# Last tiles of the output projection rearranged, 104-column expert operands, and experts chosen by eight-maxima instructions

## The chip, the core and the metric

The kernel runs on one core of one Trainium2 chip. The metric is the device time of one launch in microseconds (us). The kernel before takes 936.5 us, the median of three runs between 936.16 and 936.84. PE is the matrix engine, PEld its loads of the stationary operand, DVE the vector engine, ACT the scalar engine, POOL the general engine and SP the engine that issues most transfers.

## The reference, cut to what matters

```python
x = x + merged @ p['w_out']                                   # output projection, residual
x = x + hier_moe(rmsnorm(x, p['g_ffn']), ...)                 # 1024 + 32 rows of 1024
def hier_moe(h, ...):
    lg = hf @ w_rg + b_rg                                     # 4 group logits
    g_top = argmax(lg)
    le = (hf @ w_re + b_re).reshape(-1, 4, 8)                 # 32 expert logits
    top_v, top_i = top_k(le[g_top], 2)                        # two experts of that group
    ...
    y += (silu(hf @ w_gate[e]) * (hf @ w_up[e]) * weight) @ w_down[e]    # 32 experts, width 256
```

Everything ahead of this (input projection, pooling branch, convolution branch, gates) is the same in both kernels.

## The kernel before

The 1056 rows are 8 tiles of 128 rows and a last one of 32 (`LAST`), the decode rows. A product in full precision is made of three passes in fp32r: each operand is split into a high and a low part, and hi x hi, lo x hi and hi x lo are added up in PSUM.

**Input side (0 to 456 us).** `product` (L1773) multiplies 128-column weight panels with the normalised rows, 352 at a time; DVE runs the convolution taps beside it.

**Output projection (456 to 577 us).** `out_part` (L1961) makes 18 pieces, n = 0 to 17: half h = n div 9 of the 1024 columns, row tile t = n mod 9. One piece is 8 chunks x 3 terms = 24 matmuls of 512 columns. The stationary operand is 128 columns of `hT` in which the parts of the merged rows lie; for the last tile 32 of them are rows, and the rest of the product is not used. DVE adds the residual (`x1`, L1545) when a piece is done. In the second half PE interleaves, with the pieces, the transposes of the tile before (`h2_turn`, L1902, which wait for that add) and its router logits (`logits`, L1915).

**Norm of the second half.** ACT takes squares and the root, DVE the reciprocal (`root2`) and then the scaled rows `h2_tile` (L1455), which SP stores to `H2` in memory; the tile of 32 rows is instead multiplied on POOL (L768) and scaled on ACT (L1027).

**Router.** `choose(q)` works on two batches of tiles, 0 to 5 and 6 to 8, all on DVE: the group of the greatest logit (first of equals), the 8 expert logits of that group, the first and second maximum by a compare, a numbering and a minimum each, then the one-hot rows `Ek`, their sum `A` in bf16, and two products with the row numbers, `slot_rows`. Most steps wait for the one before (`chain`). PE's `ranks` (L1931, L1933) counts the rows of each expert, DVE's `place` (L1534 to L1538) makes from this the one-hot slots `where`, and PE's `find` (L1945) turns them into a list of 104 row numbers for each expert. `keep_running` (L1796) are matmuls whose result nobody reads; each call of it makes two instructions.

**Experts (598 to 903 us).** 32 steps. POOL gathers 104 rows (`X`), PE transposes them (`x_turn`, L2010), ACT and DVE split them into `XT`, `XT_hi` and `XT_lo`, whose 128-column rows are filled up with zeros once; PE makes gate and up (`step`, L2049 and L2056: 2 + 21 instructions of 512 columns), transposes the result (L2018) and makes the down product of the expert before (`down`, L2033, 12 matmuls). SP loads 3 MB of weights for each step into four buffers in turn (L651); a load waits until the step that used the buffer is over, and the load for the fifth expert also for the first gather. ACT (L1032, L1071) and DVE (L1597, L1631) split the weights. The order of every engine's work is written out by hand.

**Tail (903 to 935 us).** The expert rows come back, are weighted and added, and the last norm is made.

Of the kernel before, what the change touches and what calls it, by code (L numbers as in the profile page):

```python
# [15 lines left out]
P = 128  # L16
# [20 lines left out]
G = 4  # L37
# [21 lines left out]
def build(nc, I, O):  # L59
    with ExitStack() as ctx:  # L60
# [35 lines left out]
        m_parts_end = hT[:, 2 * KD * FULL:2 * HT].rearrange("p (a k c) -> p a k c", a=2, k=KD)  # L96
# [88 lines left out]
        io_e = const("io_e", [P, E])  # L185
# [7 lines left out]
        zero_b = const("zero_b", [P, 4 * GE], BF16)  # L193
        slot_i = const("slot_i", [P, CAP], I32)
        valid = const("valid", [P, 1])
        assert cur[0] <= r_wo + 4096
        N9 = [P, TILES]
        m1 = const("m1", N9, start=r_s + 8192)
        m2 = const("m2", N9)
        nmax = const("nmax", [P, 1])  # L200
# [4 lines left out]
        og = const("og", [P, WIDE, G])  # L205
        gm = const("gm", [P, 2, WIDE])
        gsel = const("gsel", [P, 2, WIDE])
        les = const("les", [P, WIDE, E])
        te = const("te", [P, WIDE, E])
        oe = const("oe", [P, 2, WIDE, E])  # L210
        oes = const("oes", [P, WIDE, E])
# [146 lines left out]
        s_h2cD = sem("s_h2cD")  # L358
        s_ek = sem("s_ek")
        s_lo = sem("s_lo")  # L360
        s_np = sem("s_np")
# [190 lines left out]
        PREP = 10  # L552
# [4 lines left out]
        def _(sp):  # L557
# [66 lines left out]
            def h2_store(t):  # L624
                n = P if t < TILES - 1 else LAST
                if t < TILES - 1:
                    sp.wait_ge(s_h2, t + 1)
                else:
                    sp.wait_ge(s_h2e, 1)
                sp.dma_start(H2[t * P:t * P + n, :], h2[0:n, t % 2, :]).then_inc(s_h2st[t % 2], 16)  # L630
# [88 lines left out]
        def _(pool):  # L719
# [27 lines left out]
            pool.memset(zero_b[:], 0.0)  # L747
            pool.iota(row_i[:], pattern=[[-P, TILES]], base=int(TOP), channel_multiplier=0)
            pool.iota(part_i[:], pattern=[[0, 1]], base=0, channel_multiplier=-1)
# [8 lines left out]
            pool.tensor_scalar(io_e[:], io[:, 0:E], 1.0, -2.0 * E, ALU.mult, ALU.add)  # L758
            link(pool.tensor_scalar(valid[:], row_lo[:], -float(LAST), None, ALU.is_gt))
# [3 lines left out]
            pool.wait_ge(s_rc, 16 * 6)  # L763
            pool.wait_ge(s_h2st[0], 16 * (TILES // 2))
            for h in range(2):
                pool.wait_ge(s_res, (h + 1) * TILES)
                cols = slice(h * 512, (h + 1) * 512)
                pool.tensor_tensor(h2[0:LAST, 0, :].rearrange("r (c p) -> r p c", c=KD)[:, h * 64:(h + 1) * 64, :],  # L768
                                   x1[0:LAST, TILES - 1, cols].rearrange("r (p c) -> r p c", c=KD),
                                   g_ffn_b[0:LAST, cols].rearrange("r (p c) -> r p c", c=KD), ALU.mult).then_inc(s_xg8, 1)  # L770
            pool.wait_ge(s_o, 2 * TILES)
            pool.memset(X[:], 0.0).then_inc(s_ct, 1)

# [48 lines left out]
        def _(act):  # L822
# [183 lines left out]

            def rows_low(q):
# [17 lines left out]
            act.wait_ge(s_xg8, 2)  # L1025
            act.wait_ge(s_rs2, TILES)
            act.activation(h2[0:LAST, 0, :], h2[0:LAST, 0, :], ACT.Copy, scale=rstd[0:LAST, TILES - 1:TILES]).then_inc(s_h2e, 1)  # L1027
# [114 lines left out]
        def _(dve):  # L1142
# [336 lines left out]
            def choose(q):  # L1479
# [4 lines left out]
                ogb, oesb, lesb = og[:, 0:nb, :], oes[:, 0:nb, :], les[:, 0:nb, :]  # L1484

                def first_max(vals, best, eq, least, n, pick=None):

                    chain(dve.tensor_reduce(best, vals, AX.X, ALU.max))
                    chain(dve.tensor_tensor(eq, vals, b3(best, n), ALU.is_equal))
                    chain(dve.scalar_tensor_tensor(out=eq, in0=eq, scalar=-2.0 * n,  # L1490
                                                   in1=io[:, 0:n].unsqueeze(1).to_broadcast((P, nb, n)),
                                                   op0=ALU.mult, op1=ALU.add))
                    chain(dve.tensor_reduce(least, eq, AX.X, ALU.min))
                    if pick is not None:
                        chain(dve.tensor_tensor(pick, eq, b3(least, n), ALU.is_equal))

                def in_group(part, out):
                    return dve.tensor_tensor(out.rearrange("p t (g e) -> p t g e", g=G),
                                             ogb.unsqueeze(3).to_broadcast((P, nb, G, E)),
                                             part.unsqueeze(2).to_broadcast((P, nb, G, E)), ALU.mult)  # L1500

                top = [gm[:, k, 0:nb] for k in range(2)]
                first_max(lg, gmax[:, lo:hi], tg[:, 0:nb, :], top[0], G, ogb)
                if hi == TILES:
                    chain(dve.tensor_tensor(og[:, nb - 1, :], og[:, nb - 1, :], valid[:].to_broadcast((P, G)), ALU.mult))
                picked = tmp[:, 0, 0:nb, :].rearrange("p t (g e) -> p t g e", g=G)
# [11 lines left out]
                for k in range(2):  # L1518
                    in_group(oe[:, k, 0:nb, :], Ek[:, k, lo:hi, :]).then_inc(s_ek, 1)
# [20 lines left out]
            for n in range(2 * TILES):  # L1540
# [13 lines left out]
                if h == 1:  # L1554
# [5 lines left out]
                    if t == EARLY + 1:  # L1560
                        place(0)
# [587 lines left out]
```

## Time and profile before

| | us |
|---|---|
| median of three runs | 936.5 |
| profiled execution, its own time | 937.19 |
| its span, first to last instruction | 935.4 |
| input side | 0 to 456 |
| output projection | 456 to 577 |
| router after the last piece, up to the first expert | 577 to 598 |
| experts | 598 to 903 |
| tail | 903 to 935 |

The profiled execution lies 0.7 us above the median, and 1.8 us of its time are outside the span. PE is busy 916.6 us of the span, DVE 697.5, ACT 444.2, POOL 84.5. The stages are cut at the first matmul of a line or, for the end of the experts, at the last of the down products.

### The profile page before, as it was taken

Reading aid. Unit: us, or ns where it says so; the run is one execution under the profiler, and the core shown is the slowest. Engines: PE = TensorE matmul, PEld = TensorE weight load, DVE = VectorE, ACT = ScalarE, POOL = GpSimd, SP = SyncE. Lnnn points to the kernel's source line nnn. Section 1 sums busy time; section 2 is a strip of 40 time slices with the busy share of each in tenths; the row PEclk is TensorE's granted clock in tenths of the full one; section 3 lists DMA queues with packets and bytes.
Section 4 is the critical chain, followed back from the end, with each engine's and each line's share of the span. In section 5 each row is a group of like instructions: output and inputs, shape, how many; then the busy total and the mean of one; then the engine's idle time right before and its main releaser. Section 6 shows DMA issues by size and latency. Waiting matters only on the chain.

```text
span 935.4 us, 13521 instructions
## 1 busy us (share of the span) xinstructions
PE 916.6 (98%) x5006; PEld 812.7 (87%) x5006; DVE 697.5 (75%) x956; ACT 444.2 (47%) x705; POOL 84.5 (9%) x110
## 2 busy tenths in 40 slices
PE   8999999999999999999999999999999999999995
PEld 6999999999999999999988888777777878787862
DVE  5648797777887877537731338799898989898977
ACT  6612211221111128932400334478778787878755
POOL 0000000010000000000000002321212122222110
PEclk9999999999999999999999999999999999999999
DMA  9020111111111310112511675599999999999978
GB/s 302 15 68 23 46 46 46 40 37 46 52 39 45 91 45 26 34 34 90 165 57 44 219 261 184 209 331 370 356 380 363 387 368 377 375 381 371 365 240 348
DMA packets 75147, 170.14 MB, mean 182 GB/s; under 512 B 11067, under 2 KB 48459, under 8 KB 62801
## 3 DMA queue, kind: packets, MB, share of 16 engines
q1 hardware_dynamic: 65873, 152.05, 45.9%
q0 software_dynamic: 9216, 17.32, 5.8%
q8 instruction: 36, 0.59, 0.3%
q14 instruction: 22, 0.18, 0.1%
HBM read 156.83 MB, written 22.47 MB: 192 GB/s over the span
## 4 chain that ended last, share of the span: by engine, by line
PE 90%; DVE 5%; DMA 2%; issue 2%; ACT 1%; SPq 0%; POOLq 0%; DVEq 0%; ACTq 0%
PE ps L1773 44%; PE ps L2056 16%; PE ps L1961 10%; PE ps L2033 9%; PE ps L2049 3%; PE ps L2010 2%; PE ps L1915 1%; PE ps L2018 1%; DVE x L1735 1%; DMA xs<-in_x_prompt 1%; DVE hT L1147 1%; PE ps L1796 1%; PE ps L1851 1%; PE ps L1902 1%; DMA yy<-YK 1%
## 5 line engine op out<-in xcount | busy, mean ns | idle before, releaser
L1773 PE MATMUL ps<-hT,w_hi 128*128 128x352 f32 x1344 | 328.6, 326 | 0.8 <-DVE hT L1147 0.8
L1773 PEld LDWEIGHTS ps<-hT,w_hi 128*128 128x128 f32 x1344 | 235.1, 188 | 1.9 <-DVE hT L1147 1.2
L1773 PE MATMUL ps<-hT,w_lo 128*128 128x352 f32 x672 | 218.0, 324 | 0.0
L1221 DVE SCALAR_TENSOR_TENSOR C<-V,w_dw,C 128x1086 f32<-128x1086 f32 x120 | 154.8, 1344 | 0.3
L1597 DVE TENSOR_TENSOR wgu_lo<-wgu,wgu_hi 128x1024 fp32r<-128x1024 f32 (+1 forms) x128 | 133.7, 1086 | 1.5 <-ACT wgu_hi L1032 1.3
L1773 PEld LDWEIGHTS ps<-hT,w_lo 128*128 128x128 f32 x672 | 125.9, 187 | 0.0
L1032 ACT ACTIVATE wgu_hi<-wgu 128x1024 fp32r<-128x1024 f32 x124 | 114.5, 955 | 8.4 <-PE ps L2056 4.8
L2056 PE MATMUL ps<-wgu_hi,XT_hi 128*128 128x512 f32 x224 | 100.0, 447 | 0.0
L1631 DVE TENSOR_TENSOR wdn_lo<-wdn,wdn_hi 128x1024 fp32r<-128x1024 f32 x62 | 73.2, 1222 | 26.9 <-ACT wdn_hi L1071 26.9
L1961 PE MATMUL ps<-wo_hi,hT 128*128 128x512 f32 x288 | 91.6, 399 | 0.0
L2056 PE MATMUL ps<-wgu_lo,XT_hi 128*128 128x512 f32 x224 | 88.2, 394 | 0.0
L1154 DVE TENSOR_TENSOR w_lo<-w_raw,w_hi 128x1024 fp32r<-128x1024 f32 (+1 forms) x44 | 45.2, 1027 | 57.7 <-ACT w_hi L833 57.7
L2056 PE MATMUL ps<-wgu_hi,XT_lo 128*128 128x512 f32 x224 | 88.2, 394 | 0.0
L888 ACT ACTIVATE S<-ps 128x352 f32<-128x352 f32 x30 | 13.7, 465 | 104.6 <-PE ps L1773 104.6
L1961 PEld LDWEIGHTS ps<-wo_hi,hT 128*128 128x128 f32 x288 | 53.0, 188 | 11.6
L1071 ACT ACTIVATE wdn_hi<-wdn 128x1024 fp32r<-128x1024 f32 x62 | 62.3, 1063 | 0.0
L1961 PE MATMUL ps<-wo_lo,hT 128*128 128x512 f32 x144 | 56.9, 395 | 0.0
L1545 DVE TENSOR_TENSOR x<-xr,ps 128x512 f32<-128x512 f32 (+1 forms) x18 | 12.3, 685 | 59.7 <-PE ps L1961 59.7
L2056 PEld LDWEIGHTS ps<-wgu_hi,XT_hi 128*128 128x128 f32 x224 | 42.1, 188 | 16.9 <-DVE wgu_lo L1597 4.8
L2056 PEld LDWEIGHTS ps<-wgu_hi,XT_lo 128*128 128x128 f32 x224 | 42.1, 188 | 15.5 <-issue 7.2
L795 POOL DMA_INDIRECT YK<-Y,s_now x32 | 34.6, 1081 | 225.0 <-DVE Y L1621 225.0
L2033 PE MATMUL ps<-wdn_hi,AT_hi 128*128 128x512 f32 x124 | 51.2, 413 | 0.0
(286 smaller groups left out, 1489.3 us busy)
## 6 DMA issues: line engine op xcount, KB each, us to landing
wgu<-in_w_gate SPq DMA_DIRECT2D x32, 1024.0 KB, 15.0
wgu<-in_w_up SPq DMA_DIRECT2D x32, 1024.0 KB, 18.3
wdn<-in_w_down SPq DMA_DIRECT2D x32, 1024.0 KB, 18.3
w_raw<-in_w_in SPq DMA_DIRECT2D x28, 512.0 KB, 3.9
yy<-YK SPq DMA_DIRECT2D x16, 512.0 KB, 8.2
xs<-in_x_prompt SPq DMA_DIRECT2D x8, 512.0 KB, 7.4
wo_raw<-in_w_out SPq DMA_DIRECT2D x8, 512.0 KB, 5.1
xr<-in_x_prompt SPq DMA_DIRECT2D x16, 256.0 KB, 2.7
```

Of the source, the lines that this page charges most:

```text
L795: pool.indirect_dma_start(out=YK, out_offset=bass.IndirectOffsetOnAxis(ap=s_now[0:CAP, u:u + 1], axis=0), in_=Y[u][0:CAP, :], in_offset=No ...
L1032: act.activation(wgu_hi[j][:], wgu[u][:, :, PIECES[j], :], ACT.Copy).then_inc(s_gh, 1)
L1071: op = act.activation(halves[c][:], wdn[u][:, c, :], ACT.Copy)
L1154: dve.tensor_tensor(w_lo[s][:, 0:K], w_raw[s][:, 0:K], w_hi[s][:, 0:K].bitcast(F32), ALU.subtract).then_inc(s_wlo, 1)
L1221: op = dve.scalar_tensor_tensor(out=C[:, g, :], in0=V[:, g, k:k + CWID], scalar=w_dw[:, g, k:k + 1], in1=C[:, g, :], op0=ALU.mult, op1=ALU ...
L1597: dve.tensor_tensor(wgu_lo[u][:, :, PIECES[j], :], wgu[u][:, :, PIECES[j], :], wgu_hi[j][:].bitcast(F32), ALU.subtract).then_inc(s_gl, 1)
L1631: op = dve.tensor_tensor(wdn_lo[u][:, c, :], wdn[u][:, c, :], halves[c][:].bitcast(F32), ALU.subtract)
L1773: op = pe.matmul(ps[:, bank_of(m, c), 0:CH], a[s][:, k, :], r[:, k, c * CH:(c + 1) * CH], start=(k == 0 and q == 0), stop=(k == K - 1 and ...
L1961: op = pe.matmul(ps[:, n % 4, :], a, w[h][k // 2][:, k % 2, :], start=(k == 0 and q == 0), stop=(k == KD - 1 and q == 2))
L2033: m = pe.matmul(ps[:, 4 + 2 * b + h, :], a[:, c, :], w, start=(c + q == 0), stop=(c == KF - 1 and q == 2))
L2049: pe.matmul(both, XT[:, c, :], wgu[u][:, :, c, :], start=(c == 0), stop=False)
L2056: m = pe.matmul(both, a[:, c - WHOLE, :], w, start=(c + q == 0), stop=(c == KD - 1 and q == 2))
```

## The change

- The last row tile: the high and the low part of its 32 rows lie side by side for each chunk, so that one 128-column stationary operand holds both. Two matmuls a chunk (with the high and with the low part of the weights) take the place of three; DVE adds the two 32-row parts of the result in a second addition. This makes lo x lo as a fourth term.
- `h2` of tile 7 is made as that of tile 8: POOL multiplies, ACT scales. DVE's `h2_tile` for it is gone.
- `choose`: the group as before, without the one-hot; -1e30 is added to the logits of the other groups; `max` gives the eight greatest of 32 for each tile and `max_index` their places; a minimum and a maximum order the two, one comparison makes both `Ek`, one addition `A`. The rows past the end of the last tile get a number that matches none.
- The product of `Ek` with the high row number moves from DVE to POOL (`rows_high`). `place` is cut in two, and `swap` moves behind the first gather.
- The row numbers come out of `find` directly (the offset 2048 is put into its first matmul); the first gather's numbers are made by one instruction rather than two.
- In the expert matmuls, the stationary operands have 104 columns rather than 128, and their results 104 rows; the zero fills are gone.
- `keep_running(0, 6)` ahead of the second `ranks` becomes `keep_running(0, 3)`.

```diff
-        m_parts_end = hT[:, 2 * KD * FULL:2 * HT].rearrange("p (a k c) -> p a k c", a=2, k=KD)
+        m_parts_end = hT[:, 2 * KD * FULL:2 * HT].rearrange("p (k a c) -> p a k c", a=2, k=KD)
...
+            pool.wait_ge(s_h2st[1], 16 * (TILES // 2 - 1))
+            x1_times_g(TILES - 2, 0)
+            rows_high(0)
+            x1_times_g(TILES - 2, 1)
             pool.wait_ge(s_h2st[0], 16 * (TILES // 2))
...
+            x1_times_g(TILES - 1, 0)
+            x1_times_g(TILES - 1, 1)
             pool.wait_ge(s_o, 2 * TILES)
             pool.memset(X[:], 0.0).then_inc(s_ct, 1)
+            rows_high(1)
...
+                if t == TILES - 2:
+                    h2_scaled(t)
+            h2_scaled(TILES - 1)
...
+                chain(dve.tensor_reduce(gmax[:, lo:hi], lg, AX.X, ALU.max))
+                chain(dve.tensor_tensor(tgb, lg, b3(gmax[:, lo:hi], G), ALU.is_equal))
...
+                for t in range(lo, hi):
+                    m = dve.max(best[:, t, :], only[:, t - lo, :])
+                chain(m)
+                for t in range(lo, hi):
+                    m = dve.max_index(at_best[:, t, :], best[:, t, :], only[:, t - lo, :])
+                chain(m)
...
+                dve.tensor_tensor(Ek[:, :, lo:hi, :], numbers.to_broadcast((P, 2, nb, GE)),
+                                  pair[:, :, 0:nb].unsqueeze(3).to_broadcast((P, 2, nb, GE)), ALU.is_equal).then_inc(s_ek, 2)
+                dve.wait_ge(s_ek, 2 * q + 2)
+                dve.tensor_tensor(A[:, lo:hi, :], Ek[:, 0, lo:hi, :], Ek[:, 1, lo:hi, :], ALU.add).then_inc(s_cum, 1)
...
+                if t < TILES - 1:
+                    dve.tensor_tensor(x1_half, xr[0:rows, n % 2, :], ps[0:rows, n % 4, :], ALU.add).then_inc(s_res, 1)
+                else:
+                    chain(dve.tensor_tensor(x1_half, xr[0:rows, n % 2, :], ps[0:rows, n % 4, :], ALU.add))
+                    dve.tensor_tensor(x1_half, x1_half, ps[LAST:2 * LAST, n % 4, :], ALU.add).then_inc(s_res, 1)
...
-                        place(0)
+                        place_ranks(0)
                     if t < TILES - 1:
                         root2(t)
+                    if t == EARLY + 1:
+                        place_slots(0)
+                    if t < TILES - 2:
                         h2_tile(t)
...
+                        both = hT[:, o:o + P]
+                        terms = ((both, wo_hi), (both, wo_lo))
...
-            keep_running(0, 6)
+            keep_running(0, 3)
...
-                            m = pe.matmul(ps[:, 4 + 2 * b + h, :], a[:, c, :], w, start=(c + q == 0),
+                            m = pe.matmul(ps[0:CAP, 4 + 2 * b + h, :], a[:, c, 0:CAP], w, start=(c + q == 0),
...
-                            m = pe.matmul(both, a[:, c - WHOLE, :], w, start=(c + q == 0), stop=(c == KD - 1 and q == 2))
+                            m = pe.matmul(both, a[:, c - WHOLE, 0:CAP], w, start=(c + q == 0), stop=(c == KD - 1 and q == 2))
```

## Rows read from the trace of the kernel before

**Rows 1.** The page, part 4: chain that ended last, share of the span by line.
```profile
PE ps L1773 44%; PE ps L2056 16%; PE ps L1961 10%; PE ps L2033 9%; PE ps L2049 3%; PE ps L2010 2%; PE ps L1915 1%; PE ps L2018 1%; DVE x L1735 1%; DMA xs<-in_x_prompt 1%; DVE hT L1147 1%; PE ps L1796 1%; PE ps L1851 1%; PE ps L1902 1%; DMA yy<-YK 1%
```
**Rows 2.** Stretches: length, busy PE PEld DVE ACT POOL, clock, DMA share, GB/s.
```profile
582.80:587.40 4.60, 4.60 (x15) 3.70 (x14) 3.98 (x23) 2.63 (x5) 0.81 (x1) 0.56 1.01 406
...
590.00:596.10 6.10, 6.10 (x34) 5.34 (x31) 5.33 (x16) 0.00 (x0) 3.92 (x3) 1.00 0.46 152
...
612.00:622.00 10.00, 10.00 (x53) 8.01 (x52) 9.70 (x14) 7.80 (x12) 3.13 (x2) 1.00 0.87 335
...
868.00:878.00 10.00, 10.00 (x52) 8.05 (x51) 8.69 (x12) 7.53 (x12) 1.03 (x1) 1.00 1.02 375
```
**Rows 3.** Chain in order of time, projection to first expert: start, us, what.
```profile
455.98 58.02 PE ps L1961 x249
...
571.31 0.69 DVE x L1545
...
578.14 0.67 DVE x L1545
...
581.76 0.25 DVE L L1472
...
587.88 0.36 DVE tmp L1534
...
590.14 6.14 PE ps L1796 x28
```
**Rows 4.** Timeline, DVE and POOL, 569 to 578: start, us, [idle before].
```profile
569.39 2.08 DVE L1455 SCALAR_TENSOR_TENSOR h<-x,rstd,g_ffn_b 128x1024 f32<-128x1024 f32 x1
...
574.60 1.44 POOL L768 TENSOR_TENSOR h<-x,g_ffn_b 32x512 f32<-32x512 f32 x1 [67.86 <-DMA H<-h]
574.81 1.25 DVE L1538 TENSOR_TENSOR swap<-gm 128x6 f32<-128x6 f32 x1
...
576.29 2.01 DVE L1455 SCALAR_TENSOR_TENSOR h<-x,rstd,g_ffn_b 128x1024 f32<-128x1024 f32 x1
```
**Rows 5.** Groups by line and shape, DVE, 561 to 590: busy us, mean ns.
```profile
L1545 DVE TENSOR_TENSOR x<-xr,ps 32x512 f32<-32x512 f32 x1 | 0.7, 655 | 0.0
...
L1490 DVE SCALAR_TENSOR_TENSOR te<-te,io 128x24 f32<-128x24 f32 x2 | 0.4, 182 | 0.1
...
L1534 DVE TENSOR_TENSOR tmp<-Ek,ps 128x192 f32<-128x192 f32 x1 | 0.4, 353 | 0.0
...
L1498 DVE TENSOR_TENSOR A<-og,oes 128x96 bf16<-128x96 f32 x1 | 0.3, 257 | 0.0
...
L1513 DVE TENSOR_TENSOR gsel<-gm 128x3 f32<-128x3 f32 x1 | 0.2, 157 | 0.0
```
**Rows 6.** Chain in order of time, experts: start, us, what.
```profile
641.03 2.80 PE ps L2033 x12
...
644.92 4.85 PE ps L2056 x21
...
650.50 2.79 PE ps L2033 x12
```
**Rows 7.** Weight loads of PE by line: duration ns min/median/max, first and last start.
```profile
L1999 PEld LDWEIGHTS ps<-A,one_b x9: 95/96/118, 589.7 to 589.9; 128*128 128x128 bf16 x9
...
L1945 PEld LDWEIGHTS ps<-slot_rows,where x18: 122/205/206, 581.7 to 589.7; 128*104 128x104 bf16 x18
...
L2056 PEld LDWEIGHTS ps<-wgu_hi,XT_hi x224: 186/188/190, 599.0 to 895.2; 128*128 128x128 f32 x112
```
**Rows 8.** Loads of wgu, 604 to 640 and 820 to 860: issue to landing.
```profile
DMA to landing us min/median/max: 4.8/7.8/10.2
...
DMA to landing us min/median/max: 18.0/22.2/26.3
```
**Rows 9.** Timeline: first load for the fifth expert on SP; ACT near the end.
```profile
604.13 0.33 SPq L651 DMA_DIRECT2D wgu<-in_w_gate  x1
...
875.80 2.01 ACT L1032 ACTIVATE wgu_hi<-wgu 128x1024 fp32r<-128x1024 f32 x2 [1.72 <-DMA wgu<-in_w_up]
```

More of the change, by code:

```diff
@@ L204, in build @@
         tg = const("tg", [P, WIDE, G], start=r_w + 23104)
[L205 to L211, printed above, removed]
+        gm = const("gm", [P, WIDE])
+        best = const("best", [P, TILES, E])
+        at_best = const("at_best", [P, TILES, E], U32)
+        pair = const("pair", [P, 2, WIDE])
         g_col = const("g_col", [P, KD])
@@ L1483, in choose @@
                 le = L[:, lo:hi, G:NR].rearrange("p t (g e) -> p t g e", g=G)
[L1484 to L1505, printed above, removed]
@@ L1518, in choose @@
-                for k in range(2):
-                    in_group(oe[:, k, 0:nb, :], Ek[:, k, lo:hi, :]).then_inc(s_ek, 1)
-                for k in range(2):
-                    dve.wait_ge(s_ek, 2 * q + k + 1)
-                    chain(dve.tensor_tensor(slot_rows[:, k, lo:hi, 0], Ek[:, k, lo:hi, :], b3(row_hi[:, lo:hi], GE), ALU.mult))
+                tgb = tg[:, 0:nb, :]
+                only = tmp[:, 0, 0:nb, :]
+                chain(dve.tensor_reduce(gmax[:, lo:hi], lg, AX.X, ALU.max))
@@ new lines, in choose @@
+                chain(m)
+                dve.tensor_tensor(pair[:, 0, 0:nb], at_best[:, lo:hi, 0], at_best[:, lo:hi, 1], ALU.min)
+                chain(dve.tensor_tensor(pair[:, 1, 0:nb], at_best[:, lo:hi, 0], at_best[:, lo:hi, 1], ALU.max))
+                numbers = io_end[:].unsqueeze(1) if hi == TILES else io[:].unsqueeze(1).unsqueeze(1)
+                dve.tensor_tensor(Ek[:, :, lo:hi, :], numbers.to_broadcast((P, 2, nb, GE)),
+                                  pair[:, :, 0:nb].unsqueeze(3).to_broadcast((P, 2, nb, GE)), ALU.is_equal).then_inc(s_ek, 2)
@@ L1535, in place, with place_slots @@
                 chain(dve.tensor_reduce(rank[:, :, lo:hi], tmp[:, :, 0:nb, :], AX.X, ALU.add))
+            def place_slots(q):
+                lo, hi = BATCHES[q]
+                nb = hi - lo
                 for k in range(2):
                     placed(k, lo, hi).then_inc(s_where, 1)
-                chain(dve.tensor_tensor(swap[:, lo:hi], gm[:, 0, 0:nb], gm[:, 1, 0:nb], ALU.is_gt))
             for n in range(2 * TILES):
@@ L1573, in _ @@
             choose(1)
-            place(1)
+            place_ranks(1)
+            place_slots(1)
             def passes_and_weights():
                 dve.tensor_tensor(dg[:], L[:, :, 0:G], b3(gmax[:], G), ALU.subtract).then_inc(s_ra, 1)
-                dve.tensor_tensor(ex[:], m2[:], m1[:], ALU.subtract).then_inc(s_ra, 1)
+                dve.tensor_tensor(swap[:], at_best[:, :, 0], at_best[:, :, 1], ALU.is_gt)
+                dve.tensor_tensor(ex[:], best[:, :, 1], best[:, :, 0], ALU.subtract).then_inc(s_ra, 1)
                 dve.wait_ge(s_cnt, 1)
@@ L1651, in step @@
                     dve.wait_ge(s_tx, it)
-                    for half in end_AT:
-                        dve.memset(half[:, :, CAP:P].bitcast(F32), 0.0)
                     at_lo(u, it, end_AT)
@@ L1939, in find @@
                 if q == 0:
[L1940 removed]
+                    pe.matmul(ps[0:CAP, FIND_BANK, 0:4 * GE], one_b[:, 0:CAP], base_b[:], start=True, stop=False)
                 for k in range(2):
@@ L2048, in step @@
                 for c in range(WHOLE):
-                    pe.matmul(both, XT[:, c, :], wgu[u][:, :, c, :], start=(c == 0), stop=False)
+                    pe.matmul(both, XT[:, c, 0:CAP], wgu[u][:, :, c, :], start=(c == 0), stop=False)
                 pe.wait_ge(s_xtD, it + 1)
```

131 lines of the change are left out of this document (68 added, 63 removed).

## The prediction

> **What bounds the kernel now.** I read the chain that ended last first, then its pieces in order of time, then the stretches. The chain lies on PE nearly throughout, and 44% of it is the input side, which the change leaves alone [rows 1]. The rest falls into three parts with different limits.
>
> In the projection 249 matmuls of PE stand in the chain as one piece of 58.02 us without a gap, 0.233 us each [rows 3]. A matmul taken away there is time taken away.
>
> From 562 to 590 us the chain goes through DVE: the additions of pieces 16 and 17 at 571.31 and 578.14, the logits of the last tile at 581.76, and then 28 instructions of `keep_running` from 590.14 for 6.14 us [rows 3]. DVE makes both additions late, because it does something longer first: `h2_tile` for 2.08 us and 2.01 us, right ahead of them [rows 4]. In the second `choose` PE only turns over `keep_running`, at 0.56 of the full clock, that is at 1.2 GHz for most of it [rows 2].
>
> In the experts one step takes 9.47 us (641.03 to 650.50), PE without a gap: 4.85 us for 21 matmuls, 0.231 each, 2.80 for 12 down products and the rest [rows 6]. But the transfers fall behind at the same time. Early, a gate or up load lands 7.8 us after its issue in the median, late 22.2 [rows 8], while the transfer engines go from a share of 0.87 to 1.02 [rows 2]. At 875.80 the lead is used up: ACT has waited 1.72 us for an up load [rows 9]. So this stage ends when the weights are there. Its stream begins at 604.13, once the first expert's matmuls have freed their buffer [rows 9]. From this follows the rule of my sum: what comes ahead of 604 moves the whole rest of the kernel; what makes PE faster behind 604 is mostly lost, and what makes it slower costs in full, as PE has no slack either.
>
> **The change part by part.** I give times on the clock of the old trace and sum against the profiled 937.19 us.
>
> *First half, last piece.* 16 matmuls instead of 24: 8 x 0.233 = 1.87 us, all of it on PE's path [rows 3]. DVE's second addition (0.655 us [rows 5]) is read by nobody before PE comes back to that bank four pieces later: nothing. Without that cover it would cost 0.69.
>
> *Second half, up to the last logits.* Four edits work together. Old: piece 17 is added from 578.14 to 578.81 [rows 3]. New: the first `choose` is shorter (below), so `h2_tile` of tile 6 is over before piece 16 ends, and PE needn't wait for its addition. Piece 17 takes 16 x 0.233 = 3.73 us instead of 5.6, and is done near 574.7 rather than 576.7. `h2_tile` of tile 7 (2.01 us) is no longer on DVE [rows 4]. Two additions, 2 x 0.655 + 0.04, end at about 576.1. PE has the logits of tile 7 to do until about 576.5, so that is late next. The transposes of the last tile start at 576.5 instead of right behind the addition, 578.85: 2.35 us. What follows (copy, logits, 581.76) moves along. Against this stands POOL. Its one product of 32x512 takes 1.44 us, and a DVE instruction on 6 columns, `swap`, that takes 157 ns of its kind [rows 5] lasted 1.25 us beside it and ended with it [rows 4]. New are four more POOL products (two of 128x512, two of `rows_high`). For 128 rows I take the 1.44 us of 32, as the lanes work side by side; the bounds are that and four times as much, 5.8. On DVE each may hold up one instruction with two SBUF inputs by 1.1 us. The second of tile 7 and the first of tile 8 fall near `where` and piece 17, where some 0.6 us are free. I count 0.15 us of loss, bounds 0 and 1.2, and take 2.2 us of gain. ACT's `h2_scaled` of tile 7 stands ahead of the squares of tile 8 and holds them only if POOL is slow. SP's store for tile 7 comes from ACT at about 574.8, earlier than before, and the loads queued behind it on SP with it.
>
> On the row that shows DVE held by POOL the Trainium skill (SBUF — State Buffer) has a rule: the port pair that DVE and GpSimd share is locked for a full instruction and the loser fully blocks. The trace agrees with 1.25 us against 0.157, and by that rule the loss is the upper bound.
>
> *Second `choose`.* Old: from the end of the last logits' row (582.01) and 0.03 to the first step of `place` at 587.88, 5.84 us [rows 3]. New: five steps on 12 columns, some 0.2 each with the wait (182 ns for 24 [rows 5]) = 1.0; the masked logits on 96 columns at the 257 ns of `A` + 0.04 = 0.3; three `max`, three `max_index`; two orderings, 0.27; `Ek` in one, 0.353 + 0.04; `A` 0.257 [rows 5]. No row shows the eight-maxima instructions. They sweep 32 columns, so the lower bound is the smallest instruction, 157 ns each, 0.94 us for six; the upper is 353 ns as for 192 columns, with `max_index` counted twice, 3.2 us [rows 5]. Nearest is 24 columns at 182 ns; I take 0.18 and 0.25, 1.3 us for the six. Sum 3.5, and 0.4 until PE's `ranks` are back, for which DVE now waits: 3.9, a gain of 1.9 (bounds 0 and 2.3). Behind that wait `place_slots` is queued, and `find` waits for it. `rows_high` runs beside it on POOL, behind the fill of `X`, which can begin with the last matmul of piece 17, some 10 us ahead of `find`: nothing, unless the fill or the product takes several us. In the first `choose` the six tiles cost at my prices about as much less, 1.7 us, hidden by PE's piece 16; at the upper prices it gets longer than before and takes up to 2 us back.
>
> *Clock.* `keep_running` ahead of the second `ranks` falls from 12 instructions to 6. At 1.2 GHz 15 took 4.60 us [rows 2], so 6 take 1.9 to 2.6, about what `choose` leaves to fill. If the clock is still low in the next six, `find` comes 0.5 us later. I count that in full; bounds 0 and 3 (28 instructions at half clock for a part).
>
> *First gather.* Its numbers come one instruction earlier (0.28 us), but PE is in its 28 instructions until 6.14 us after `find`, and they hide it [rows 3]: nothing. The gather now falls more into the loads of the fourth expert and DVE's weight split, which starts 1.1 us earlier because the fills are gone. I count 0.3 us of loss.
>
> *104 columns.* The 512 moving columns are not changed, and the load of the next operand lies under the running matmul: 188 ns of 231 [rows 6, 7]. Bounds: nothing, or that the part over 512 columns at 2.4 GHz (0.231 - 0.213 = 0.018 us) falls with the columns by 24/128, 0.0034 x 33 x 32 = 3.5 us of PE time. Of either only what comes before the stream is full counts: 0.2 us.
>
> Sum: -1.87 - 2.2 - 1.9 + 0.5 + 0.3 - 0.2 = -5.4 us. The profiled 937.19 becomes 931.8; the median, 0.7 below it, 931.1.
>
> **The rivals.**
>
> *The narrow operand loses a fast load (slower).* PE loads 128 bf16 columns in 96 ns, but 104 in 122 at best, which is the full clock [rows 7]: the narrower one is the slower. If the expert operands lose 26 ns in the same way, and it shows between matmuls, 33 x 32 x 26 ns = 27 us, on a PE without slack: 958. It decides from the first 0.005 us a matmul, which would eat the whole gain. 
>
> *The maxima are dear.* At the upper prices the second `choose` gives nothing and the first one takes 1 us back: -2.5, 934.0. For it: no row; against it: 24 columns at 182 ns. Chance 0.12.
>
> *The clock comes back late.* PE has more holes than before between 576 and 584; half of the 28 instructions at 1.2 GHz is +3: 934.1. For it: the old clock returned only under 12 instructions without a hole. Chance 0.14.
>
> *The stream doesn't move.* If the transfers of the last-loaded early expert, not PE, set when the next load starts, the gain is lost and 936 stays. Against it: the load at 604.13 follows PE's last matmul of the first expert [rows 9]. Chance 0.06.
>
> *The narrow operand frees PE and the transfers follow.* Up to 3.5 us more if the stream has slack that I don't see; half of it, 929.4. Against it: the share of 1.02 [rows 2]. Chance 0.10.
>
> **How the numbers follow.** My forecast, 931.1, has 0.50, with its own range 929.5 to 933. Range for 8 in 10: 929.0 to 934.9; it leaves out the lost stream, the slow rival and some edges. This kernel's measurement can tell about 0.2%, 1.9 us. Faster than 934.6: forecast, freed PE, dear maxima and most of the late clock, 0.81. Within 0.2%: the lost stream and the rest of the late clock, 0.11. Slower: 0.08.
>
> **What would show it.** Right: the last piece of each half in 3.7 us; the addition of piece 17 no longer behind `h2_tile`; from the last logits to `where` about 2 us less; the first expert's matmuls at about 592.7 instead of 598.1; steps of 9.4 to 9.5 us, and ACT's wait for an up load near 870. Wrong: matmuls in the experts over 0.24 us apart; `max_index` over 0.5 us; a PE clock below 1.00 in the 28 instructions; a load for the fifth expert that starts late.

## The result, and the profile after

The changed kernel takes 928.75 us (median of 4 runs), the kernel before 936.67 beside it: a ratio of 0.9915, 95% interval 0.9902 to 0.9929. A second measurement gives 928.58 against 936.35, 0.9917 (0.9903 to 0.9930). That is 7.9 us and 7.8 us less. The forecast was 5.4 us less, 931.1, and the time lies 0.25 us below the lower end of the range. The direction was right, the size was not.

The chain of the changed kernel, in order of time (start, us, what):

```profile
455.90 56.24 PE ps L1982 x241
...
571.32 1.91 DVE where L1537
573.23 0.60 DVE x L1563
573.86 0.69 DVE x L1564
...
577.03 0.25 DVE L L1496
...
578.62 0.39 DVE best L1522 x3
579.04 0.59 DVE at_best L1525 x4
...
581.05 0.37 DVE tmp L1545
...
583.30 6.14 PE ps L1814 x28
...
591.49 1.08 PE ps L2070 x2
```

Against [rows 3]: the projection's piece of the chain has 241 matmuls where 249 stood, the last logits are added at 577.03 instead of 581.76, the first step of `place` stands at 581.05 instead of 587.88, the 28 fillers at 583.30 instead of 590.14. Up to there 6.84 us are gone. Up to the first expert it is a little less, 6.6 us. The rest comes in the experts. The rows for it are the weight loads of PE at the first matmuls of a step, and in the changed kernel also at the matmuls behind them (duration ns min/median/max, first and last start). First the kernel before, then the changed one:

```profile
L2049 PEld LDWEIGHTS ps<-wgu,XT x64: 186/192/223, 598.0 to 890.4; 128*128 128x128 f32 x64
```

```profile
L2070 PEld LDWEIGHTS ps<-wgu,XT x64: 166/172/198, 591.5 to 882.1; 128*104 128x104 f32 x64
...
L2077 PEld LDWEIGHTS ps<-wgu_hi,XT_hi x224: 166/168/168, 592.4 to 886.9; 128*104 128x104 f32 x112
```

The distance from the first expert to the last falls from 292.4 to 290.6 us. So the lead grows from 6.6 us at the first expert to 8.3 at the last, and the span falls by 8.3 (935.4 to 927.1). What follows the last expert is as long as before.

| | before | after |
|---|---|---|
| 28 fillers begin | 590.14 | 583.30 |
| first expert | 598.0 | 591.5 |
| last expert | 890.4 | 882.1 |
| span | 935.4 | 927.1 |

### The profile page after: what moved, and what is told of

Read it like the earlier page. It is cut to its first block, busy times and chain, and to the rows that moved or that the text cites. A ratio compares the mean times of both kernels' runs of the same rounds, so it can differ in the third digit from the quotient of the medians.

```text
span 927.1 us, 13470 instructions
## 1 busy us (share of the span) xinstructions
PE 909.0 (98%) x4984; PEld 784.8 (85%) x4984; DVE 692.0 (75%) x942; ACT 445.2 (48%) x706; POOL 91.0 (10%) x119
## 4 chain that ended last, share of the span: by engine, by line
PE 91%; DVE 4%; DMA 2%; ACT 1%; issue 1%; SPq 0%; POOLq 0%; ACTq 0%; DVEq 0%
PE ps L1791 45%; PE ps L2077 16%; PE ps L1982 10%; PE ps L2054 9%; PE ps L2070 3%; PE ps L2031 2%; PE ps L1930 1%; PE ps L2039 1%; DVE x L1753 1%; PE ps L1920 1%; DMA xs<-in_x_prompt 1%; DVE hT L1171 1%; PE ps L1814 1%; PE ps L1869 1%; DMA yy<-YK 1%
## 5 line engine op out<-in xcount | busy, mean ns | idle before, releaser
L2077 PE MATMUL ps<-wgu_hi,XT_hi 128*104 128x512 f32 x224 | 100.1, 447 | 0.0
L2077 PE MATMUL ps<-wgu_hi,XT_lo 128*104 128x512 f32 x224 | 88.3, 394 | 0.0
L1982 PE MATMUL ps<-wo_hi,hT 128*128 128x512 f32 x272 | 87.9, 399 | 0.0
L2077 PE MATMUL ps<-wgu_lo,XT_hi 128*104 128x512 f32 x224 | 87.8, 392 | 0.0
L1982 PEld LDWEIGHTS ps<-wo_hi,hT 128*128 128x128 f32 x272 | 50.1, 188 | 10.9
L2077 PEld LDWEIGHTS ps<-wgu_hi,XT_hi 128*104 128x104 f32 x224 | 37.6, 168 | 21.5 <-DVE wgu_lo L1620 5.2
L2077 PEld LDWEIGHTS ps<-wgu_hi,XT_lo 128*104 128x104 f32 x224 | 37.6, 168 | 19.7 <-issue 7.8
L1561 DVE TENSOR_TENSOR x<-xr,ps 128x512 f32<-128x512 f32 x16 | 11.0, 687 | 54.8 <-PE ps L1982 54.8
L2054 PE MATMUL ps<-wdn_hi,AT_hi 128*104 128x512 f32 x124 | 50.6, 408 | 0.0
```

What stands on the lines that cost most here:

```text
L1982: op = pe.matmul(ps[:, n % 4, :], a, w[h][k // 2][:, k % 2, :], start=(k == 0 and q == 0), stop=(k == KD - 1 and q == len(terms) - 1))
L2054: m = pe.matmul(ps[0:CAP, 4 + 2 * b + h, :], a[:, c, 0:CAP], w, start=(c + q == 0), stop=(c == KF - 1 and q == 2))
L2077: m = pe.matmul(both, a[:, c - WHOLE, 0:CAP], w, start=(c + q == 0), stop=(c == KD - 1 and q == 2))
```

## The experiments

On the experts three theories stand against each other. B is the prediction's: the stream of weights sets their end, so that a shorter PE step is lost. A: PE sets the steps, and the stream follows. C came out of the runs with less PE work and with less traffic: both limits lie close together. The runs on the stages ahead of the experts undo or isolate single steps of the prediction. A median is uncertain by about 1 us, so that differences below that are read from traces where a trace shows them, and are called open where none does.

### The narrow operands alone

```diff
-                    pe.matmul(both, XT[:, c, :], wgu[u][:, :, c, :], start=(c == 0), stop=False)
+                    pe.matmul(both, XT[:, c, 0:CAP], wgu[u][:, :, c, :], start=(c == 0), stop=False)
...
-                            m = pe.matmul(both, a[:, c - WHOLE, :], w, start=(c + q == 0), stop=(c == KD - 1 and q == 2))
+                            m = pe.matmul(both, a[:, c - WHOLE, 0:CAP], w, start=(c + q == 0), stop=(c == KD - 1 and q == 2))
```

(and the same in the down product; the zero fills are dropped)

> The kernel before with one part of the change alone: 104-column stationary operands in the expert matmuls, without the zero fills. Theory A (PE sets the length of an expert step, the transfers follow it): a step gets about 0.05 us shorter, as in the changed kernel, where the lead over the kernel before grows evenly from 6.58 us at the first expert to 8.24 at the last; 32 x 0.052 = 1.7 us less, about 935.0, and the last down weights land earlier by as much. Theory B (the prediction's: the stream of transfers sets the end of the experts): not over 0.2 us less, 936.5, and the last down weights land when they did.

Measured: 934.68 against 936.41, ratio 0.9984 (0.9975 to 0.9993): 1.7 us less. The distance between the experts falls by as much as in the changed kernel, here from its weight loads and its chain:

```profile
L2041 PEld LDWEIGHTS ps<-wgu,XT x64: 166/172/198, 596.9 to 887.6; 128*104 128x104 f32 x64
```

```profile
579.90 0.72 PE ps L1907 x16
...
589.02 6.14 PE ps L1788 x28
```

290.7 us from the first to the last. That is what A forecast (935.0), and B's 936.3 or more is out. The second fence tells something else. Ahead of the experts this kernel is the kernel before, but its fillers begin at 589.02, those of the profiled execution before at 590.14. One row of the chain before is part of it:

```profile
580.56 1.18 PE ps L1915 x16
```

The same 16 logit matmuls took 1.18 us there and 0.72 here, which is 0.46 of the 1.12 us. PE's granted clock was 0.50 there from 580.50 to 581.80 (1.2 GHz), after PE had waited 0.46 us for the addition of piece 17; here PE didn't wait for it, and the clock was 1.00 (2.4 GHz) from 576 to 590. Another 0.66 us was lost ahead of the logits: 0.3 us before piece 17 ends, the rest where POOL's product falls. There it held up `swap` (1.25 us), here `h2_tile` (2.74 us instead of 2.01, while `swap` took 0.16). So the profiled execution that the prediction was worked out on was 1.1 us later in this stage than this one. Its own time, 937.19, lies 0.5 us above the median beside the changed kernel, which accounts for the profiles differing by 8.3 us and the medians by 7.9.

The other side of it, the changed kernel with 128 columns again (the same edit backwards):

> The changed kernel with 128-column expert operands and their zero fills again. Theory A (PE sets the expert steps): 1.7 us more than the changed kernel, 930.4, steps of 9.47 us. Theory B (the stream sets the end): within 0.3 us of the changed kernel's 928.75.

Measured: 930.93, ratio to the kernel before 0.9942 (0.9928 to 0.9955), 2.2 and 2.4 us above the changed kernel's two medians. Its weight loads:

```profile
L2078 PEld LDWEIGHTS ps<-wgu,XT x64: 186/192/223, 591.6 to 883.9; 128*128 128x128 f32 x64
```

It reaches the first expert when the changed kernel does (591.6) and the last 1.8 us later, 292.3 after the first. So all but the narrow operands is worth 5.5 us together (936.41 less 930.93). For the narrow operands the medians give 1.7 us alone and 2.2 to 2.4 with the rest, the distances 1.7 both times; the medians' intervals don't part these.

### The two other parts by themselves

The last row tile alone (its two matmuls a chunk, the second addition, the norm of tile 7 on POOL and ACT), with the old choice of experts:

```diff
-                    for q, (a, w) in enumerate(((hi, wo_hi), (lo, wo_hi), (hi, wo_lo))):
+                        terms = ((both, wo_hi), (both, wo_lo))
...
-                        h2_tile(t)
+                    if t < TILES - 2:
+                        h2_tile(t)
```

> The kernel before with the last row tile alone rearranged: two matmuls a chunk, the second addition, and the norm of tile 7 on POOL and ACT. Theory A: 8 x 0.233 = 1.87 us in the first half; in the second the old first choice of experts still makes the addition of piece 16 late by some 0.7 us, so of the 2.35 us there about 1.6 come; together 3.5, and up to 0.45 more if the last logits run at the full clock: 932.7 to 933.2. Theory B (POOL's products hold DVE up on the path): at most 2.5 us, 934.2 or more.

And the router alone (`choose` with `max` and `max_index`, `rows_high`, the offset in `find`, six fillers):

> The kernel before with the router's part alone: the eight-maxima instructions, the high row numbers on POOL, the row numbers straight out of the search, half the filler ahead of the second ranks. Theory A: the second choice gets 2.1 us shorter and the first one lets the addition of piece 16 be made about 0.8 us earlier: 2.9 us, about 933.8. Theory B (the shorter filler keeps the clock low into the 28 fillers and gives back the gain): 28 fillers over 7 us in place of 6.1, 935 or more.

Measured: 933.85 (0.9973, 0.9961 to 0.9984) and 934.82 (0.9986, 0.9977 to 0.9995), 2.6 and 1.6 us less. The expectations had 932.7 to 933.2 and about 933.8, so both gave less than forecast. The router's rival, slow fillers, is not seen: its 28 fillers took 6.29 us at a clock of 1.00. Together they would give 4.2; the kernel with both gives 5.5. A gap of 1.3 us is near what the medians can tell, but the traces show where it arises: ahead of the last transposes. Timeline of DVE with the tile alone, then PE's chain with the router alone:

```profile
567.53 2.06 DVE L1468 SCALAR_TENSOR_TENSOR h<-x,rstd,g_ffn_b 128x1024 f32<-128x1024 f32 x1
569.45 0.66 DVE L1560 TENSOR_TENSOR x<-xr,ps 128x512 f32<-128x512 f32 x1
...
575.00 0.68 DVE L1563 TENSOR_TENSOR x<-x,ps 32x512 f32<-32x512 f32 x1
```

```profile
576.19 1.71 PE ps L1921 x16
577.90 1.01 PE ps L1911 x8
```

With the tile alone the old `choose` is so long that `h2_tile` of tile 6 still runs into the addition of piece 16 (569.45; in the changed kernel 568.23), and everything up to the last addition comes that much later (575.00 against 573.86). With the router alone `h2_tile` of tile 7 still stands ahead of the addition of piece 17, but that addition (576.55, 0.66 us) is over at 577.2, and PE has the 24 matmuls of piece 17 and the 16 logit matmuls of tile 7 to do until 577.90. There PE sets the last transposes, not DVE. So the tile alone frees PE and leaves DVE late, and the router alone frees DVE and leaves PE late; both gains come out only together. The 2.9 us expected for the router alone were 1.3 too much: of the 0.8 expected from the first choice only some 0.1 came (the last logits are added at 580.50, in the kernel with the narrow operands alone at 580.64), and about 0.5 went with the first gather, for which PE waits there behind the fillers (below).

### The norm of tile 7 on DVE again

```diff
-            x1_times_g(TILES - 2, 0)
...
-                    if t < TILES - 2:
+                    if t < TILES - 1:
                         h2_tile(t)
```

> The changed kernel with the scaled rows of tile 7 made by DVE again, ahead of the addition of piece 17 (POOL keeps only tile 8). Prediction's step: 2.01 us of DVE stand ahead of the addition again, which in the changed kernel ends 0.02 us before PE begins the last transposes; without POOL's products beside it the slots take 1.53 us, not 2.62; so 2.0 - 1.1 = 0.9 to 2.0 us more. Rival (PE's logits of tile 7 cover it): no change.

Measured: 931.32 (0.9945, 0.9931 to 0.9959) beside 928.58: 2.7 us more, above the upper end. The chain:

```profile
571.18 1.90 DVE where L1532
573.08 1.90 DVE h L1474
...
575.52 0.69 DVE x L1559
...
577.96 1.13 PE ps L1925 x16
```

The last addition begins at 575.52 instead of 573.86, 1.7 us late; the fillers ahead of the first expert begin 2.0 us late and the first expert 2.4. So the step of the prediction, that `h2_tile` disappears from the path, holds, with 1.7 of its 2.0 us. What comes on top stands behind the transposes: the last 16 logit matmuls took 1.13 us where the changed kernel has 0.72 (granted clock 0.56 from 577.90 to 579.10), and PE waited 0.4 us for the first gather. Both vary from execution to execution.

### Fillers ahead of the second ranks

```diff
-            keep_running(0, 3)
+            keep_running(0, 6)
             ranks(1)
```

> The changed kernel with 12 filler matmul instructions ahead of the second ranks, as in the kernel before, in place of 6. Theory (the shorter choice would have been lost behind them): PE's clock is low there and a filler takes 0.427 us, 12 end at about 582.85 instead of 580.64, the ranks come 2.1 us late, or 1 us late if the clock comes back under way: 929.6 to 930.7. Rival (the fillers bring the clock back and this is worth more): 928.6 or less.

Measured: 929.91 (0.9930, 0.9915 to 0.9945), 1.3 us above the changed kernel on another chip. The forecast range is met, but not by its mechanism: in the profiled execution nothing of that is in this place. PE's timeline:

```profile
577.33 2.84 PE L1814 MATMUL ps<-ident 128*128 128x256 f32 x12
580.46 0.22 PE L1946 MATMUL ps<-A,tri_b 128*128 128x96 bf16 x1 [0.29 <-DVE A L1533]
```

The clock was full there, 12 fillers took 2.84 us and were done before `A`. In the profiled execution of the changed kernel it was low (0.56, below), and 6 took 2.91. The first expert begins at 591.4 and the last at 882.0, as in the changed kernel (591.5 and 882.1). The 1.5 us that this execution's span is longer all lie behind the experts, for the most part in the last scatter of the expert rows, here and then in the changed kernel:

```profile
896.15 4.74 DMA YK<-Y,s_now
```

```profile
896.22 3.60 DMA YK<-Y,s_now
```

Why it took longer there is open, and so is what 12 fillers cost at the low clock.

### Where the limit of the experts lies

Less work for PE, and less traffic, in the changed kernel. The first leaves out one of the three terms for two of the eight chunks, the second loads one half of each down weight matrix and uses it twice (the source of the load and DVE's low part are cut alike, not shown):

```diff
-                                                    (XT_hi, wgu_lo[u][:, :, c, :]))):
+                                                    (XT_hi, wgu_lo[u][:, :, c, :]))[0:2 if j == 1 else 3]):
```

> The changed kernel with less PE work in the experts: the hi x lo term of two of the eight chunks is left out of the gate and up products, two matmuls of 0.230 us a step; all transfers and splits stay. Theory A (PE sets the steps, the stream has slack): steps of 8.96 us, 32 x 0.46 = 14.7 us less than the changed kernel, 914; less if the stream's limit is reached between. Theory B (the stream sets the end): at most 1 us less, 927.8; PE waits for weights instead.

```diff
+                    if src is down_v:
+                        dst = dst[:, 0:1]
...
-                    op = act.activation(halves[c][:], wdn[u][:, c, :], ACT.Copy)
+                    op = act.activation(halves[c][:], wdn[u][:, 0, :], ACT.Copy)
```

> The changed kernel with less traffic: only one of the two halves of each down weight matrix is loaded (2.5 MB a step in place of 3), and is used twice; all work of the engines stays. Theory A (PE sets the steps): the time stays within 0.5 us of 928.75, with loads that land in far less than 22 us late in the stage. Theory B (the stream sets the end): steps get shorter, by up to the 1/6 of the traffic.

Measured: 927.75 (0.9921, 0.9903 to 0.9940) and 928.28 (0.9912, 0.9897 to 0.9927), beside 928.58. A sixth less traffic gives 0.3 us, and 14.7 us less work for PE gives 0.8; neither is clear of the noise, and far from the 50 us that a sixth of the stage would be and from the 14.7. Neither theory explains both. With less traffic the stream was no longer behind: between 820 and 860 a gate or up load landed 7.2 us after its issue in the median, in the changed kernel 21.6. The waits of ACT during the experts (us in total, times, longest), changed kernel, then with less PE work:

```profile
ACT wgu_hi L1056 <- DMA wgu<-in_w_up: 1.8, 2, 1.6
```

```profile
ACT wgu_hi L1056 <- DMA wgu<-in_w_up: 28.9, 12, 4.4
```

and ACT's timeline with less PE work, the first and the last of these twelve:

```profile
728.36 2.01 ACT L1056 ACTIVATE wgu_hi<-wgu 128x1024 fp32r<-128x1024 f32 x2 [1.39 <-DMA wgu<-in_w_up]
...
874.97 2.01 ACT L1056 ACTIVATE wgu_hi<-wgu 128x1024 fp32r<-128x1024 f32 x2 [1.07 <-DMA wgu<-in_w_up]
```

With less PE work the steps take 8.97 us at first (below, two heads of a step from its chain), until 728, when the lead of the loads is used up; from then on the loads set them, (874.97 - 728.36) / 15 = 9.8 us each. If the 9.8 us hold for the whole stage, the stream is the slower of the two all the time, against steps of 9.42 in the changed kernel (the 9.47 of [rows 6] less 0.05). But it starts with a lead, and this lead lasts just to the end of the changed kernel. This is theory C.

```profile
643.73 0.86 PE ps L2070 x2
...
652.70 0.86 PE ps L2070 x2
```

Two runs test it. Both cuts at once, in the changed kernel:

> The changed kernel with both cuts at once: the hi x lo term of two chunks left out of gate and up, and half of each down weight matrix loaded and used twice. Theory C (two limits close to each other: PE's steps, and the stream of transfers, which takes some 283 us from the first load of the fifth expert whatever PE does): with the stream out of the way the 14.7 us of PE come out whole, 914. Rival (something else holds the steps at 9.4 us, the splits of DVE or ACT): about 927 again.

And the cut of PE work in the kernel before (the first diff of this section, in the kernel before):

> The kernel before with the hi x lo term of two chunks left out of gate and up, 14.7 us of PE work less; all transfers stay. Theory C: the stream of the kernel before has some 3.3 us to spare (it takes 283 us from the first load of the fifth expert, and 12.3 follow its last landing), so 3 us less, 933.2, and no more. Theory B (the prediction's, no slack at all): 936. Theory A (PE alone): 921.6.

Measured: 914.04 (0.9754, 0.9738 to 0.9770), and 933.03 (0.9961, 0.9947 to 0.9975) beside 936.73. C forecast 914 and 933.2; A had 921.6 for the second, B 936. With the stream out of the way the 14.7 us come out whole, so DVE and ACT don't hold the steps at 9.4 us; and the kernel before had 3.7 us to spare, of which the narrow operands took 1.7. First loads of a step once more, less PE work, both cuts, and less PE work in the kernel before:

```profile
L2070 PEld LDWEIGHTS ps<-wgu,XT x64: 165/173/298, 591.3 to 879.9; 128*104 128x104 f32 x64
```

```profile
L2074 PEld LDWEIGHTS ps<-wgu,XT x64: 166/172/198, 591.1 to 867.5; 128*104 128x104 f32 x64
```

```profile
L2049 PEld LDWEIGHTS ps<-wgu,XT x64: 186/192/223, 597.8 to 886.8; 128*128 128x128 f32 x64
```

Where the stream decides, the distance from the first to the last expert is 288.6 us (879.9 - 591.3) and 289.0 (886.8 - 597.8), in either kernel. The kernel before stood 3.4 above this floor, the changed one stands 2.0 above it. (The median with less PE work shows only 0.8 of the 2.0: its four runs lie between 926.66, the profiled one, and 931.69.)

### The first gather

The changed kernel, run again beside the others:

> The changed kernel itself beside the three others, on the same chip: 928.75, and 7.9 us less than the kernel before. If the profiled execution of the kernel before was a late one in the 20 us ahead of the experts, as the kernel with only the narrow operands suggests (the same code there, 1.1 us earlier), the medians differ by less than the profiles do: 7.1 to 7.9 against 8.35.

Its median is in the first section. Its profile is of a late execution (931.19 of its own), and shows where this one lost. Its chain, to be read against the first one of the changed kernel, which has 1.08 us for the pair at L2070:

```profile
584.29 5.67 DMA X<-H,g_now
...
592.02 2.00 PE ps L2070 x2
594.03 3.48 PE ps L2077 x12
```

The gather lasts 5.67 us, not the 3.9 from its issue to its landing before, since it now falls into the loads of the fourth expert (the next run takes these away, and it lands in 3.9 again). PE has no fillers left and waits 0.7 us for it, and behind this wait its clock is low for the first matmuls of the first expert. The stretch there, with the clock third from the end:

```profile
592.00:595.00 3.00, 2.98 (x5) 1.58 (x6) 2.76 (x16) 1.56 (x3) 0.00 (x0) 0.50 0.29 83
```

Three kernels try to mend this or make it worse. The loads of the fourth expert behind the first gather:

```diff
-            load((WB - 1) * E, 0, WB - 1, (0, 1, 2), False)
             sp.wait_ge(s_xg[0], 16)
+            load((WB - 1) * E, 0, WB - 1, (0, 1, 2), False)
```

> The changed kernel, but the loads of the fourth expert are issued behind the first gather, not ahead of it. Theory (the first gather takes 4.9 to 5.7 us, not 3.9 as before, because it now falls into these loads): it lands some 3 us after its issue; the 28 fillers hide that, so PE's first expert begins 8.08 us after the fillers in each execution, and the time is 0.3 us less than the changed kernel's 928.6, with a smaller spread. Rival (the gather's time is its own): it lands in 4.9 us again, no change; or the later loads delay the stream of transfers and the end comes up to 3 us later.

and, with this, `keep_running(0, 10)` for `keep_running(0, 14)` ahead of the first expert:

> As the kernel with the gather first, and with 20 filler instructions ahead of the first expert in place of 28. Theory: the gather lands as the fillers end, 8 x 0.219 = 1.75 us less, 926.6, unless the transfers, which have about 1.6 us to spare, end the stage first. Rival: the gather is late or the clock falls in the gap, 928 or more.

and the shorter filler alone:

> The changed kernel with 20 filler instructions ahead of the first expert in place of 28, nothing else. Theory: the gather lands when it did, so PE waits 1.7 us for it and nothing is gained; where the clock falls in that wait, the first expert's matmuls run at half of it and up to 2 us are lost: 928.6 to 930.6. Rival (the gather isn't the limit there): 1.75 us less.

Measured: 928.70 (0.9921, 0.9907 to 0.9934), 929.17 (0.9925, 0.9911 to 0.9938) and 929.74 (0.9923, 0.9908 to 0.9938), beside 936.25. None beats the changed kernel beyond the uncertainty, and the 926.6 of the second did not come. With the gather first and 20 fillers, weight loads and ACT's wait:

```profile
L2070 PEld LDWEIGHTS ps<-wgu,XT x64: 166/172/201, 590.2 to 881.8; 128*104 128x104 f32 x64
```

```profile
ACT wgu_hi L1056 <- DMA wgu<-in_w_up: 14.9, 8, 2.9
```

The gather lands in 4.0 us, as it did in the kernel before, and the first expert begins 1.3 us earlier (590.2), but the last one only 0.3 earlier: ACT now waits 14.9 us for loads. The moved loads have taken part of the lead that the stream had, and most of the gain is given back, as C would have it. With the shorter filler alone PE waits 2.7 us for the gather, and then the pair at L2070 takes 2.01 us: the clock has fallen again. A wait alone doesn't decide that: with the gather first and 20 fillers PE waited 0.8 us at the same place, and the pair took 1.08 us at a clock of 1.00.

## Why the prediction was wrong in size, point by point

**What bounds the experts: the step that failed.** The prediction read two rows, a transfer share of 1.02 and ACT's wait of 1.72 us at 875.80 [rows 2, 9], and concluded that the stage ends when the weights are there, and that a shorter PE step behind 604 is mostly lost. Three things were wrong in this. ACT's wait was no wait of PE: the split that ACT began at 875.80 was done at 877.8, and PE began the step that uses it at 880.82. The list of PE's waits in the experts of the kernel before has one line, and no load in it; the prediction made no use of this list:

```profile
PE ps L2018 <- DVE act_out L1644: 0.5, 1, 0.5
```

The share of 1.02 tells that the transfers queue, not that somebody waits for them: with a sixth less traffic the time stays within the noise (0.3 us). And the growing latency [rows 8] was a lead being used up, which I took as used up when it lasted just to the end. So the 0.2 us for the narrow operands were 1.7. The rival named for this, that the narrow operand frees PE and the transfers follow (929.4, chance 0.10), is what happened. Its price was taken at half of 3.5 us, 1.75; the kernels with and without the narrow operands give 1.7 between the first and the last expert, with the other edits and without them. That the two numbers agree is luck, for the account of *where* the gain would arise was wrong too. It is not a part of each of 33 matmuls: the 21 matmuls of a step are 0.231 us apart with 128 columns and with 104 (4.86 us for 21). It is some 0.05 us a step, at the pair at the head of the step and in the down product, in the chain of the kernel before (beside the 2.80 of [rows 6]), then of the changed one:

```profile
644.04 0.88 PE ps L2049 x2
```

```profile
643.70 2.76 PE ps L2054 x12
...
646.67 0.86 PE ps L2070 x2
```

Both follow transposes that are 0.09 to 0.1 us apart (0.73 us for 8, 0.21 for 2), less than a load takes; that the load shows there for this reason is argued, not tested.

**The narrow operand loses a fast load (0.08): did not happen.** The loads went down from 188 to 168 ns with the columns. The argument against it held: there was no fast load to lose. The Trainium skill (TensorE: Matmul & The Clock Gate, Weight-path perf modes) makes fast weight load depend on 128 weights and a type other than FP32; a load that gets shorter with fewer columns, 168 against 188 ns, agrees with its being off for this type.

**First half, 1.87: right.** 8 matmuls fewer, 1.78 us less in that piece of the chain; the second addition is seen nowhere.

**Second half up to the last logits, 2.2: the steps right, the size open.** The last transposes begin at 574.59 instead of 578.86; 4.27 less the 1.87 of the first half is 2.40. But 578.86 is the late execution's: in the kernel with the narrow operands alone, the same code there, they begin at 578.20, and 1.74 remain. The 0.46 us by which the last logits ran faster than in the profile before stand in no term of the prediction; they are that execution's low clock. POOL did block DVE. Timeline of the changed kernel:

```profile
569.00 1.30 POOL L770 TENSOR_TENSOR h<-x,g_ffn_b 128x512 f32<-128x512 f32 x1 [3.21 <-DVE x L1561]
...
570.62 2.62 DVE L1537 TENSOR_TENSOR where<-slot_f,rank 128x624 bf16<-128x624 f32 x2
570.62 1.95 POOL L770 TENSOR_TENSOR h<-x,g_ffn_b 32x512 f32<-32x512 f32 x1 [0.32 <-DMA H<-h]
...
572.64 1.87 PE L1930 MATMUL ps<-w_r,h2T 128*128 128x36 f32 x16
574.59 1.06 PE L1920 MATMUL ps<-ident,x 32*128 32x32 f32 x8
```

`where` took 2.62 us beside POOL's product (1.53 in the kernel with the tile alone, where POOL's product began 0.3 us before its end), at the place that the prediction named, and the product 1.95 instead of the 1.28 of the next one. But PE had the logits of tile 7 to do until 574.5, and the second addition ended at 574.55. A product of 128 rows took 1.30 us, near the 1.44 of 32 rows that the prediction used.

**Second choice, 1.9: right, 2.1.** From the end of the last logits' row to `place` 3.8 us (3.9 forecast). Three `max` took 0.39 us and three `max_index`, of two instructions each, 0.59, together 0.98 against 1.3; "the maxima are dear" is out.

**Clock, 0.5 lost: did not come.** Stretches of the changed kernel (length, busy PE, PEld, DVE, ACT, POOL, clock, DMA share, GB/s):

```profile
577.00:580.70 3.70, 3.64 (x19) 2.56 (x19) 3.17 (x20) 3.70 (x5) 2.60 (x2) 0.56 0.94 299
580.70:583.30 2.60, 2.53 (x25) 1.95 (x26) 1.69 (x6) 0.72 (x3) 0.32 (x1) 0.98 1.01 419
583.30:589.40 6.10, 6.10 (x29) 5.07 (x28) 5.31 (x11) 0.00 (x0) 4.33 (x3) 1.00 0.81 308
```

The clock is low only where DVE's `choose` is the path and PE has little but fillers to do, and back by the second fillers. "The clock comes back late" is out for the 28 fillers; but it was low in another place, at the first expert, in two executions where PE waited for the gather.

**First gather, 0.3 lost: right in the profile, 0.26** (6.84 at the fillers, 6.58 at the first expert); it varies with the execution.

**The sum.** Without the narrow operands 5.2 forecast, 5.5 measured with 128 columns. That these are so close is partly luck: the clock term that didn't come (0.5) and the choice (0.2) are worth 0.7 more than forecast, and against the execution that was not late the second half is worth 0.45 less. Of the 2.35 us between forecast and median, the narrow operands are 1.5 by the distances and 2.0 by the medians; the rest is what these other terms leave. The range reached to the right rival's 929.4, but not to that rival together with a clock term that didn't come.

## What to carry to other kernels

A busy share of the transfers at one and a growing latency do not yet bound a stage: look for who waits. Here the matrix engine waited for no load, and so it set the steps, although an engine ahead of it did wait. How far a lead lasts is worked out from the rates (here 9.8 against 9.42 us a step), and tells how much can still be gained. And a place where one edit frees DVE and another frees PE ahead of the same instruction has to be costed with both together, since each alone gave less than its share.

## What the runs showed of the hardware that was not expected

- `max` over 32 columns on DVE: 0.13 us each. `max_index`: two instructions, 0.20 us together.
- An fp32r stationary operand of 104 columns loads in 168 ns, of 128 in 188; a bf16 one went the other way, 122 at best against 96 [rows 7]. With 512 moving columns the step got only some 0.05 us shorter by it, and the spacing of its 21 matmuls stayed at 0.231 us.
- In one execution, after PE had waited 0.7 us for the first gather, its clock was at the lower level (0.50, 1.2 GHz) from 592 to 595: the pair at the head of the first expert took 2.00 us where 1.08 stood, and with the 12 matmuls behind it 1.6 us were lost. In another, after 0.8 us at the same place, it was at the upper one (1.00).
- The first gather of 104 rows landed 3.9 to 4.0 us after its issue where the loads of the fourth expert didn't fall beside it, and 4.9 to 5.9 us after it where they did.
- The same code reached the same place 1.1 us apart in two executions, with the 16 logit matmuls at 1.18 and 0.72 us, and POOL's product beside another DVE instruction. A step-by-step sum made on one profiled execution carries that much.
